# Normalised rows and glu products in plain column order, transposes with a column step, in a hybrid encoder layer

**Trace summary.** How to read it: one execution, slowest core, us unless ns; L and a number is a source line. 1 busy time by engine, 2 the same in 40 slices (tenths; PEclk the granted TensorE clock), 3 DMA queues, 4 the chain that set the end, 5 groups by cost and what they waited for, 6 DMA issues and landing times.

```text
span 2136.2 us, 30272 instructions
## 1 busy us (share of the span) xinstructions
PE 2088.9 (98%) x10268; PEld 1724.5 (81%) x10268; DVE 1303.8 (61%) x1645; ACT 1071.7 (50%) x1584; POOL 517.3 (24%) x653
## 2 busy tenths in 40 slices
PE   8999999999999999999999999999999999999997
PEld 7788888888788888897888888757887788887886
DVE  5654233465555233565553434469998899899994
ACT  4453333244542332345523232147877788787884
POOL 4251011220451011213500112122122334334221
PEclk9999999999999999999999999999999999999999
DMA  8212323443123323452122235579999988996862
GB/s 231 92 40 92 96 79 99 156 150 109 50 60 114 99 79 99 163 173 70 40 82 87 80 99 200 196 275 375 375 367 364 358 288 273 374 382 220 320 230 68
DMA packets 108658, 379.46 MB, mean 178 GB/s; under 512 B 13506, under 2 KB 19827, under 8 KB 82964
## 3 DMA queue, kind: packets, MB, share of 16 engines
q1 hardware_dynamic: 91812, 335.64, 43.7%
q0 software_dynamic: 16752, 42.56, 7.5%
HBM read 402.78 MB, written 34.60 MB: 205 GB/s over the span
## 4 chain that ended last, share of the span: by engine, by line
PE 74%; DMA 13%; DVE 4%; issue 4%; ACT 3%; POOL 1%; POOLq 0%; SPq 0%; ACTq 0%; DVEq 0%
PE main L514 10%; PE main L516 10%; PE main L515 10%; DMA held_wu<-w_up_e 6%; PE main L502 6%; PE main L504 6%; PE main L503 6%; DMA y<-e_yo,e_prv 4%; PE aux L548 2%; PE main L1991 2%; PE main L1993 2%; PE main L1992 2%; PE main L1979 1%; PE main L1977 1%; PE main L1978 1%
## 5 line engine op out<-in xcount | busy, mean ns | idle before, releaser
L963 DVE TENSOR_TENSOR w_lo<-raw,w_hi 128x1024 fp32r<-128x1024 f32 (+1 forms) x216 | 250.4, 1180 | 317.7 <-ACT w_hi L707 317.6
L707 ACT ACTIVATE w_hi<-raw 128x1024 fp32r<-128x1024 f32 (+1 forms) x216 | 211.5, 1005 | 142.3 <-PE main L516 73.4
L514 PE MATMUL main<-e_g_hi,w_hi 128*128 128x512 f32 x576 | 237.1, 412 | 0.0
L516 PE MATMUL main<-e_g_hi,w_lo 128*128 128x512 f32 x576 | 225.8, 392 | 0.0
L515 PE MATMUL main<-e_g_lo,w_hi 128*128 128x512 f32 x576 | 225.2, 391 | 0.0
L502 PE MATMUL main<-w_hi,e_g_hi 128*128 128x512 f32 (+1 forms) x560 | 203.4, 363 | 2.3 <-DVE e_g_lo L977 2.3
L504 PE MATMUL main<-w_hi,e_g_lo 128*128 128x512 f32 (+1 forms) x560 | 200.0, 357 | 0.0
L503 PE MATMUL main<-w_lo,e_g_hi 128*128 128x512 f32 (+1 forms) x560 | 199.9, 357 | 0.0
L2113 DVE TENSOR_TENSOR e_d_lo<-held_wd,e_d_hi 128x2048 fp32r<-128x2048 f32 x76 | 173.2, 2290 | 34.9 <-ACT e_d_hi L2042 34.9
L2113 DVE TENSOR_TENSOR e_u_lo<-held_wu,e_u_hi 128x2048 fp32r<-128x2048 f32 x76 | 173.7, 2287 | 24.3 <-ACT e_u_hi L2042 24.3
L2113 DVE TENSOR_TENSOR e_g_lo<-held_wg,e_g_hi 128x2048 fp32r<-128x2048 f32 x76 | 173.7, 2286 | 3.6 <-ACT e_g_hi L2042 3.3
(11 more groups left out here) (350 smaller groups left out, 4835.1 us busy)
## 6 DMA issues: line engine op xcount, KB each, us to landing
held_wg<-w_gate_e SPq DMA_DIRECT2D x78, 1024.0 KB
held_wu<-w_up_e SPq DMA_DIRECT2D x78, 1024.0 KB
held_wd<-w_down_e SPq DMA_DIRECT2D x76, 1024.0 KB
raw<-w_in SPq DMA_DIRECT2D x120, 512.0 KB, 3.6
raw<-w_proj_b SPq DMA_DIRECT2D x24, 512.0 KB, 3.6
raw<-w_proj_a SPq DMA_DIRECT2D x24, 512.0 KB, 3.7
raw<-w_out SPq DMA_DIRECT2D x24, 512.0 KB, 4.2
raw<-w_in SPq DMA_DIRECT2D x24, 256.0 KB, 4.5
```

Of the source, the lines that this page charges most:

```text
L514: pe.matmul(bank[:], hi[:, k, :], mov_hi[:, k, :], start=(k == 0), stop=False)
L516: mm = pe.matmul(bank[:], lo[:, k, :], mov_hi[:, k, :], start=False, stop=(k == KT - 1))
L707: act.activation(hi, buf, ACT.Copy).then_inc(w_hi_done, 1)
L963: dve.tensor_tensor(lo, buf, hi.bitcast(F32), ALU.subtract).then_inc(w_split, 1)
```

**Old kernel.**

- median of 3 runs: 2142.35 us (2132.39 to 2142.59)
- the profiled execution: 2138.0 us, span 2136.2 us, granted TensorE clock 0.995
- TensorE busy (PE): 2088.9 us, 98%
- weight loads (PEld): 1724.5 us, 81%
- VectorE (DVE): 1303.8 us, 61%
- ScalarE (ACT): 1071.7 us, 50%
- GpSimd (POOL): 517.3 us, 24%

**Computes.**

```python
x = x + merged @ w_out
x = x + hierarchical_moe(rms_norm(x, norm_ffn_g), ...)

def rms_norm(x, g):
    y = x * lax.rsqrt(jnp.mean(x * x, axis=-1, keepdims=True) + EPS)
    return y * g

# hierarchical_moe: top-1 group of 4, then top-2 of 8 experts; tokens sorted by expert, in blocks of 128
def expert_block(xblk, e):                     # xblk 128 x 1024, w_gate/w_up 1024 x 512, w_down 512 x 1024
    hid = jax.nn.silu(xblk @ w_gate[e]) * (xblk @ w_up[e])
    return hid @ w_down[e]
```

**Change tried.** The normalised rows and the glu products are written in plain column order, with plain reads. Each transpose takes its 128 columns with a step of 8 (rows) or 4 (glu products) through the new function `every`. The rows stored to DRAM and gathered from it are in plain order too. Everything after the transposes gets the same values as before.

```diff
+def every(rows, n, k):
+    return rows.rearrange("p (q k) -> p k q", k=n)[:, k, :]

 # transposes of the normalised rows, for the router (turn_h2)
-                    c = (4 * b + k) * P
-                    mm = pe.transpose(bank[:, k * P:(k + 1) * P], rows[:, c:c + P], ident)
+                    mm = pe.transpose(bank[:, k * P:(k + 1) * P], every(rows, KT, 4 * b + k), ident)

 # the normalised rows
-            dve.scalar_tensor_tensor(out=rows.rearrange("p (k q) -> p k q", q=P),
-                                     in0=x2[:, t, :].rearrange("p (q k) -> p k q", q=P),
-                                     scalar=rsf[:, t:t + 1],
-                                     in1=gf_row.rearrange("p (q k) -> p k q", q=P),
-                                     op0=ALU.mult, op1=ALU.mult).then_inc(h2_ready, 1)
+            dve.scalar_tensor_tensor(out=rows, in0=x2[:, t, :], scalar=rsf[:, t:t + 1], in1=gf_row, op0=ALU.mult, op1=ALU.mult).then_inc(h2_ready, 1)

 # transposes of a block's rows (turn_x; the same edit for the first two blocks)
-                    c = (4 * b + k) * P
-                    mm = pe.transpose(ps_x[b][:, k * P:(k + 1) * P], xg[:, c:c + P], ident)
+                    mm = pe.transpose(ps_x[b][:, k * P:(k + 1) * P], every(xg, KT, 4 * b + k), ident)

 # transposes of the glu products (turn_hidden; the same edit for the first two blocks)
-                mm = pe.transpose(ps_h[:, k * P:(k + 1) * P], hid[:, k * P:(k + 1) * P], ident)
+                mm = pe.transpose(ps_h[:, k * P:(k + 1) * P], every(hid, DE // P, k), ident)

 # the glu products (glu_up; the same edit for the first two blocks)
-            dve.scalar_tensor_tensor(out=hid.rearrange("p (k q) -> p k q", q=P),
-                                     in0=th.rearrange("p (q k) -> p k q", q=P), scalar=0.5,
-                                     in1=ps_u[:].rearrange("p (q k) -> p k q", q=P),
-                                     op0=ALU.mult, op1=ALU.mult).then_inc(hid_done, 1)
+            dve.scalar_tensor_tensor(out=hid, in0=th, scalar=0.5, in1=ps_u[:], op0=ALU.mult, op1=ALU.mult).then_inc(hid_done, 1)
```

More of the change, by code:

```diff
@@ L1633, in turn_x @@
             for k in range(4):
-                c = (4 * b + k) * P
-                mm = pe.transpose(bank[:, k * P:(k + 1) * P], xg[:, c:c + P], ident)
+                mm = pe.transpose(bank[:, k * P:(k + 1) * P], every(xg, KT, 4 * b + k), ident)
             mm.then_inc(s_x_ps, 1)
@@ L1663, in turn_hidden @@
         for k in range(DE // P):
-            mm = pe.transpose(bank[:, k * P:(k + 1) * P], hid[:, k * P:(k + 1) * P], ident)
+            mm = pe.transpose(bank[:, k * P:(k + 1) * P], every(hid, DE // P, k), ident)
         mm.then_inc(s_h_ps, 1)
@@ L1715, in glu @@
             dve.wait_ge(s_h_ps, s)
-        dve.scalar_tensor_tensor(out=hid.rearrange("p (k q) -> p k q", q=P), in0=th[s].rearrange("p (q k) -> p k q", q=P), scalar=0.5,
-                                 in1=main[2 * s + 1][:].rearrange("p (q k) -> p k q", q=P), op0=ALU.mult,
-                                 op1=ALU.mult).then_inc(s_hid_done, 1)
+        dve.scalar_tensor_tensor(out=hid, in0=th[s], scalar=0.5, in1=main[2 * s + 1][:], op0=ALU.mult, op1=ALU.mult).then_inc(s_hid_done, 1)
     held["chosen_dve"] = {"glu": glu}
```

**Estimate beforehand.** The prediction took TensorE to bound the expert loop and summed 2142 + 58 (stepped loads) - 10 (TensorE idle time) - 6 (VectorE gain) = 2184 us, range 2129 to 2212.

**Effect.** The edit hardly moved the run time (-0.42%).

The kernel after takes 2127.36 us, median of 8 runs (2126.0 to 2130.14), against 2140.89 for the kernel before in the same 8 rounds (2132.39 to 2144.16). The ratio of the two is 0.9958 with a 95% interval of 0.9944 to 0.9972: about 9 us of 2142 (6 to 12) are gained. The two medians lie 13.5 us apart, which is more than the ratio says: the eight runs of the kernel before scatter over 12 us, and in the later rounds its median was 2136 to 2137. So the ratio is used here. The profiled execution has a span of 2124.7 us, 11.5 less than before.

What follows compares the result with a forecast made beforehand.

Steps and rivals of the forecast that it cites:

- TensorE is the bound: Loop over expert blocks: TensorE busy 646.6 of 660 us, so lengthening its stream is paid almost in full.
- 26 us less of VectorE's work: Plain access saves VectorE 0.40 us in 38 blocks and about 0.9 us in 12 row tiles.
- VectorE's terms: Plain columns shorten VectorE's glu product from 1085 to 682 ns and normalised rows from 2174 to 1279.
- the 58 us: Added TensorE time: 128 stepped columns at 0.8 ns each lengthen each of 576 transposes by 0.10 us.
- The 10 us of TensorE's idle time: TensorE's idle share in the loop takes up perhaps 10 us of the stepped loads' added cost.
- the 128 ns: Eight transposes take 1.02 us of loads, 128 ns each, about the load itself, so slower loads are not hidden.
- 6 us on TensorE's waits for VectorE: Gain: TensorE's matmuls idled 11.9 us for glu; 6 us won, including a little for last row tile and end.
- The way to the other side: Stationary loads already slow enough that 16 or 32 byte steps cost nothing; only VectorE's gain left, about 2135 us.

**Why the prediction was wrong.**

I forecast 2184 us; the kernel took 2127, 0.42% less than before.

Right: TensorE is the bound, busy for 98% of the time, so that 26 us less of VectorE's work pay only a part of that. VectorE's terms were sized well: the glu product fell from 1085 to 679 ns, a row tile from 2174 to 1278.

Wrong, and the step that decided it: that each column read with a step would cost TensorE what it costs VectorE, 0.8 ns, so that every transpose grows by 0.10 us and 576 of them by 58 us. The loads do last longer (206 ns with a step of 16 bytes, 191 with 32, against 141), but eight transposes took 1.01 us from the first load to the one behind the group instead of 0.99, about 0.04 us a block with the four transposes of the glu products. With 480 of the 576 stepped loads alone put into the kernel before, the ratio was 1.0008 (0.9993 to 1.0023): the 58 us were about nothing. The 10 us of TensorE's idle time that were to take up part of that cost fall away with it. The Trainium skill, in "SBUF — State Buffer", section "Door 1: The DMA port swizzle", says that an access that crosses to a new 16-byte line pays a penalty; the longer loads agree, and VectorE's 2.1 ns per strided element of a row tile against 1.25 plain, and still the pace of TensorE does not follow.

The trace I argued from held the answer. I divided the 1.02 us that eight loads take by eight and called the 128 ns the load itself, so that nothing could be hidden. But a load lasted 141 ns in the same trace, longer than the 0.124 us from one to the next (0.99 / 8): the loads already overlapped, and 50 to 65 ns more of one were overlapped too. A duration that is longer than the pace is a latency.

Also wrong, in size and in part in place: the gain. I put 6 us on TensorE's waits for VectorE; about 9 came (11.5 between the two profiled runs), and no cost that can be measured beside them. The change gains because VectorE's two products are shorter, in two places. With only the rows plain the ratio was 0.9979, with only the glu products 0.9978, each about 0.2%, and with VectorE plain but the transposes of the expert blocks on neighbouring columns 0.9955, all of it.

The rows gain up to the first gathered rows of the loop, 4.7 us in the traces. The twelve row tiles are turned in three groups of four; from the first to the last tile of a group it was 0.9, 0.9 and 1.3 us less, with the wait of 0.84 us for the very last tile gone. Another 1.7 us came behind it: the next twelve matmuls ran in 5.40 us instead of 7.09, since a stretch at the 1.2 GHz level became one at 2.4 GHz. When the plain rows were cut into pieces that last 2.2 us again, TensorE waited for the last two tiles (0.23 and 0.36 us), and the 7.09 us were back. The stretch does not hang on the wait alone: one profile with short rows and no such wait had it too.

The glu products gain in the loop, but only in part where I looked: the matmuls' wait for the products went from 11.9 to 9.9 us. What else was won is the wait for gathered rows, 4.1 us before and none after. GpSimd issues the gathers, and an issue that begins while VectorE splits weights, reading two operands of SBUF, lasted up to 6.73 us instead of 1.05; the rows then came late by 2.30 us. The Trainium skill says in "SBUF — State Buffer", section "Who interferes with whom", that a VectorE instruction with two SBUF inputs contends with a GpSimd instruction that reads SBUF; the trace agrees, since all ten issues of over 2 us in the two traces begin inside such a split, and those that begin inside a VectorE operation with one operand in PSUM take at most 1.08 us. The other two waits, 1.25 and 0.43 us, followed gathers that began late behind a small GpSimd copy, which took 3.40 and 3.55 us instead of 0.18 as it too began inside a split. Four traces with a glu product of 1.08 us or more have 1.3 to 5.6 us of matmul waiting for gathered rows, four with 0.88 or less have none. A plain product cut into pieces until it lasted 1.13 us gave a ratio of 0.9973, the level without the glu products' gain, and its one profile, the slowest of its runs, has the wait again. That the product's length decides is shown by the times; by which order of events the shorter product keeps GpSimd's instructions out of the splits isn't. Of the 4.8 us that the loop gained in the traces 1.7 are again the clock's, a stretch at the 1.2 GHz level that lasted twice as long before; why is open.

The way to the other side that I named, loads that lose nothing and 2135 us, was the one that came about, though not by its reason: the loads do get longer, but what they gain in length is overlapped. Its gain was too small for the two reasons above.

**What to carry to other kernels.**

Price an engine's strided read by that engine's pace, from one start to the next, not by another engine's cost per element (58 us here, where nothing measurable came), and not by an instruction's duration where durations overlap. Where TensorE is the bound, put an access with a step on the operand whose latency is overlapped, here the stationary load of a transpose, and keep VectorE's reads plain. Shortening a product on an engine that seems off the path can pay through a third engine: look at whose instructions stretch while VectorE runs.

**What the hardware showed that I had not expected.**

The stationary load of 128 float32 columns lasts longer with a step of 16 bytes (206 ns) than with one of 32 (191 ns); plain columns take 141. The pace of the transposes is 0.99 to 1.01 us for eight either way.

A small difference ahead of a stretch can cost more than itself: in the kernel before, behind a wait of 0.84 us amid others, a stretch at the 1.2 GHz level made twelve matmuls of 512 columns take 1.69 us longer (7.09 - 5.40). What brings the stretch about stays open, as one trace has it without that wait.

The small copies of GpSimd stretch like its gathers: 128x2 elements took up to 6.78 us instead of 0.18 beside VectorE's splits.

The spread between runs was small in all kernels with a short glu product (0.68 to 0.88 us): 3.8 to 5.7 us in 8 to 12 runs. With a long one it was mostly larger: 16.4 us in 35 runs of the kernel before, 16.8 in 12 with the rows alone plain, 11.1 in 12 with the product in eight pieces. With the stepped loads alone, however, ten runs spread by only 5.1, so that the length sets the spread is not shown.
